# Memory keys with tokens on partitions, key rms as columns, and the halo selection inside the attention, in an eight-core hybrid encoder trunk

### What is the reference?

```python
def memory_cross_attention(h, m, w_q, w_kv, w_o, q_norm, k_norm):
    q = rms_norm((h @ w_q).reshape(B, T, X_HEADS, X_HEAD_DIM), q_norm)
    k, v = jnp.split(m @ w_kv, 2, axis=-1)
    k = rms_norm(k.reshape(B, M, X_HEADS, X_HEAD_DIM), k_norm)
    ...
    s = jnp.einsum('bthd,bmhd->bhtm', q, k).astype(jnp.float32) * (X_HEAD_DIM ** -0.5)
    p = jax.nn.softmax(s, axis=-1).astype(v.dtype)
    o = jnp.einsum('bhtm,bmhd->bthd', p, v).reshape(B, T, X_WIDTH)
    return o @ w_o

def even_mixer(...):
    q, k, v, iq, ik, iw, u = jnp.split(h @ w_in, split_pts, axis=-1)
    q = rms_norm(q.reshape(B, T, A_HEADS, A_HEAD_DIM), q_norm)
    k = rms_norm(k, k_norm)
    ya = dsa_attention(q, k, v, iq, ik, iw)     # per query the 256 keys of highest index score, 8 heads of 64
    yb = s5_mixer(u, ...)                       # complex diagonal scan, GELU, GLU
    return jnp.concatenate([ya, yb], axis=-1) @ w_out

x = x + even_mixer(rms_norm(x, norm_mix[0]), ...)
x = x + memory_cross_attention(rms_norm(x, norm_x[i]), rms_norm(mem, norm_mem[i]), ...)
x = x + conv_glu_ffn(rms_norm(x, norm_ffn[i]), ...)
```

### What was edited?

- The memory-key matmuls swap their operands: a block of 128 memory tokens is the stationary operand and a head's weights (128 columns) the moving one. Keys come out with tokens on partitions. Squares are summed along the free axis on ScalarE into one column per head, root and reciprocal act on 8 columns, one broadcast multiplication scales the keys, and 8 transposes turn them (after the attention for layer 0, inside the down projection for layer 1).
- The rms of the memory tokens and of the sparse attention's own keys are columns as well, by matmuls with one moving column. The latter is spread again through a diagonal matrix and a matmul with ones. The attention keys are scaled before the last threshold rounds, and no longer after the third scan.
- VectorE makes the selection of its own queries before the first turn of the scans 0, 3 and 2, and that of the halo queries after the maxima of the first two heads.
- The second half of the memory values and the score pairs 0 and 1 are placed between the S5 steps and behind the GLU. Half of the DMAs that spread the S5 kernel move from GpSimd's queue to SyncE's, and GpSimd's first turn of scan inputs is put behind them. The orders of the attention and of its exponentials change.

```diff
...
-            turn_back(0)
             pool.wait_ge(S("acc_full"), TILE0["u"] + 8)
             g.memset(MM[:, NG // 2:NG], 0.0).then_inc(S("mm_zero"), 1)
             feedthrough()
@@ -530,8 +538,8 @@
             pool.sem_inc(S("ks_d"), 1)
             pool.wait_ge(S("mm_zero"), 2)
             for s in range(S5L):
-                for e in range(2):
-                    shifted_kernel(pool, s, e)
+                shifted_kernel(pool, s, 1)
+            turn_back(0)
             turn_back(1)
...
-            for c in range(2):
-                ins = mm(PS[HALVES[c], 4, :], ones[HB, 0:AD], KSQ[HB, c * HALF:(c + 1) * HALF], start=True, stop=True)
+            for c in range(NBLK):
+                ins = mm(PS[:, 4, c:c + 1], KSQ[HB, c * P:(c + 1) * P], ones[HB, 0:1], start=True, stop=True)
             ins.then_inc(S("k_ms"), 1)
...
-            s5_input(3, U_LAST)
+            s5_input(3, U_LAST[:4])
             pe.wait_ge(S("xri"), 1)
+            pe.wait_ge(S("k_rms"), 3)
+            for c in range(2):
+                ins = mm(PS[HALVES[c], 4, :], ones[:, 0:AD], RDK[:, 4 * c:4 * c + 4, :].rearrange("p a b -> p (a b)"),
+                         start=True, stop=True)
+            ins.then_inc(S("k_ms"), 1)
+            s5_input(3, U_LAST[4:])
+            pe.wait_ge(S("k_ready"), 1)
             chunk_inputs(2)
...
-            def memory_keys(l, ms=range(XH)):
...
-            def memory_values(l, c):
+            def memory_keys(l, heads):
+
+                n0, t = PANEL0[f"k{l}"], TILE0[f"k{l}"]
+                for h in heads:
+                    open_panel(n0 + h)
+                    for c in range(2):
+                        if h == 0:
+                            open_acc(t + c)
+                        for k in range(KT):
+                            if h == 0 and c == 0:
+                                pe.wait_ge(S("me_g"), KT * l + k + 1)
+                            ins = mm(PS[:, BANK[t + c], h * P:(h + 1) * P], ME[l][:, k, c * P:(c + 1) * P], WB[n0 + h][:, k, :],
+                                     start=(k == 0), stop=(k == KT - 1))
+                        if h == XH - 1:
+                            ins.then_inc(S("acc_full"), 1)
+                    if l == 0 and h < XH - 1:
+                        ins.then_inc(S("k0_panel"), 1)
+
+            def memory_values(l, c, ks=range(KT)):
...
+            def turn_keys(l):
+
+                pe.wait_ge(S("kt"), 3 * l + 2)
+                for h in range(XH):
+                    for c in range(2):
+                        ins = nc.tensor.transpose(PS[:, 4 + h // 2, (h % 2) * M + c * P:(h % 2) * M + (c + 1) * P],
+                                                  KT_[:, c, h * P:(h + 1) * P], ident)
+                ins.then_inc(S("kt"), 1)
...
-            for k in range(KT):
-                pe.wait_ge(S("me_sq"), k + 1)
-                ins = mm(PS[:, 6, 0:M], ones, MSQ[:, k, :], start=(k == 0), stop=(k == KT - 1))
+            for c in range(2):
+                for k in range(KT):
+                    if c == 0:
+                        pe.wait_ge(S("me_sq"), k + 1)
+                    ins = mm(PS[:, 6, c:c + 1], MSQ[:, k, c * P:(c + 1) * P], ones[:, 0:1], start=(k == 0), stop=(k == KT - 1))
             ins.then_inc(S("me_ss"), 1)
...
-            pe.wait_ge(S("me_rms"), 1)
+            pe.wait_ge(S("me_rms"), 2)
             chunk_inputs(3)
             memory_keys(0, range(XH // 2, XH))
-
-            pe.wait_ge(S("RM"), 1)
             pe.wait_ge(S("ks"), 8)
-            for c in range(2):
-                ins = mm(PS[:, 4, c:c + 1], RM[0:1, c * P:(c + 1) * P], ones[0:1, 0:1], start=True, stop=True)
-            ins.then_inc(S("rmt"), 1)
             memory_values(0, 0)
-            memory_values(0, 1)
-
-            def memory_key_squares(l, b):
-                pe.wait_ge(S("kn_sq"), l + 1)
-                for c in range(2):
-                    ins = mm(PS[:, b + c, :], ones, KN[l][:, c * HALF:(c + 1) * HALF], start=True, stop=True)
-                ins.then_inc(S("kn_ms"), 1)
-
-            pe.wait_ge(S("bu_taken"), 2)
-            memory_key_squares(0, 6)
-            pe.wait_ge(S("rmt_taken"), 1)
-            pe.wait_ge(S("mm_in0"), S5L * 16)
-            pe.wait_ge(S("mm_in1"), S5L * 16)
...
-            pe.wait_ge(S("scanned"), 4)
...
-            ins.then_inc(S("y_full"), 1)
-
-            pe.wait_ge(S("acc_free"), TILE0["v0"] + 2)
-            pe.wait_ge(S("ys"), 2)
-            for t in range(S5L):
-                ins = nc.tensor.transpose(PS[:, 2 + t // 4, (t % 4) * P:(t % 4 + 1) * P], YS[:, t, :], ident)
-            ins.then_inc(S("yt"), 1)
 
             def score_pair(p):
 
@@ -849,6 +846,37 @@
                         if c:
                             ins.then_inc(S("s_full"), 1)
 
+            pe.wait_ge(S("bu_taken"), 2)
+            pe.wait_ge(S("k_low"), 32)
+            score_pair(0)
+            pe.wait_ge(S("acc_free"), TILE0["k0"] + 2)
+            pe.wait_ge(S("mm_in0"), S5L * 16)
+            pe.wait_ge(S("mm_in1"), S5L * 16)
...
+            memory_values(0, 1, range(2))
+            pe.wait_ge(S("scanned"), 4)
...
+            ins.then_inc(S("y_full"), 1)
+            memory_values(0, 1, range(2, 5))
+
+            pe.wait_ge(S("ys"), 2)
+            for t in range(S5L):
+                ins = nc.tensor.transpose(PS[:, t // 4, (t % 4) * P:(t % 4 + 1) * P], YS[:, t, :], ident)
+            ins.then_inc(S("yt"), 1)
+            memory_values(0, 1, range(5, KT))
...
+            score_pair(1)
             pe.wait_ge(S("acc_free"), TILE0["outy"])
             t0, n0 = TILE0["outy"], PANEL0["outy"]
             for m in range(KT):
                 n = n0 + m // 2
                 if m == 4:
-                    score_pair(1)
+                    score_pair(2)
...
 
+            near, far = range(NBLK // 2), range(NBLK // 2, NBLK)
             turn(0)
-            score_pair(2)
-            turn(1)
             pe.wait_ge(S("selected"), 1)
             spread(0)
             spread(1)
+            turn(1)
+            score_pair(3)
             turn(2)
-            score_pair(3)
+            weigh(0, near)
             turn(3)
-            weigh(0)
+            weigh(0, far)
+            halo_scores()
             turn(4)
-            weigh(2)
+            weigh(2, near)
             turn(5)
-            halo_scores()
+            weigh(2, far)
             turn(6)
-            weigh(4)
+            weigh(4, near)
             turn(7)
+            weigh(4, far)
             turn(8)
             weigh(6)
             weigh(AH)
+            pe.wait_ge(S("masked"), AH + 1)
+            turn_keys(0)
...
-            a.activation(KR[:], PS[:, 4, :], ACT.Sqrt, bias=epsc, scale=1.0 / AD).then_inc(S("k_rms"), 1)
+            a.activation(rk, PS[:, 4, 0:NBLK], ACT.Sqrt, bias=epsc, scale=1.0 / AD).then_inc(S("k_rms"), 1)
...
+            act.wait_ge(S("k_rms"), 2)
+            for c in range(NBLK):
+                ins = a.activation(RDK[:, c, :], ident, ACT.Copy, scale=rk[:, c:c + 1])
+            ins.then_inc(S("k_rms"), 1)
             chunks(0)
             halo_search(5)
+            act.wait_ge(S("k_ready"), 1)
+            act.dma_start(KI[LOW, HALF:T], KI[HB, HALF:T]).then_inc(S("k_low"), 16)
+            act.dma_start(KI[HB, 0:HALF], KI[LOW, 0:HALF]).then_inc(S("k_low"), 16)
...
+            def key_square(l, i):
+
+                c = i // XH
+                src = KT_[:, c, :] if l else PS[:, BANK[TILE0["k0"] + c], :]
+                a.activation(KT_[:, c, i % XH * P:(i % XH + 1) * P] if l == 0 else RS[:, 0:P],
+                             src[:, i % XH * P:(i % XH + 1) * P], ACT.Square, accum_out=ksum[:, i:i + 1]).then_inc(S("kt_rms"), 1)
+
+            def key_rms(l):
+
+                act.wait_ge(S("kt_rms"), 9 * l + 2 * XH)
+                for c in range(2):
+                    ins = a.activation(kf[:, XH * c:XH * (c + 1)], ksum[:, XH * c:XH * (c + 1)], ACT.Sqrt,
+                                       bias=meps[:, c:c + 1], scale=1.0 / P)
+                ins.then_inc(S("kt_rms"), 1)
+
+            def take_keys(l):
+
+                act.wait_ge(S("xk_gain"), 2)
+                act.wait_ge(S("kt"), 3 * (l + 1))
+                for b in range(2):
+                    a.activation(XK[l][:, 2 * b:2 * b + 2, :].rearrange("p a b -> p (a b)"), PS[:, 4 + b, :], ACT.Copy,
+                                 scale=gains[:, 1 + l:2 + l]).then_inc(S("xk_ready"), 1)
+
+            act.wait_ge(S("acc_full"), TILE0["k0"] + 2)
+            act.wait_ge(S("bu"), 4)
+            act.wait_ge(S("me_rms"), 2)
+            for i in range(2 * XH):
+                key_square(0, i)
+            key_rms(0)
             act.wait_ge(S("scanned"), 2)
             decays(2)
             halo_search(2)
-            act.wait_ge(S("rmt"), 1)
-            a.activation(rMT, PS[:, 4, 0:2], ACT.Copy).then_inc(S("rmt_taken"), 1)
-            halo_search(2)
-
-            def memory_key_squares(l):
```

(214 more changed lines are left out.)

76 lines of the change are left out of this document (22 added, 54 removed).

### What does the profiler show before the change?

The page is one execution under the profiler, slowest core; times in us unless marked ns, Lnnn a source line. Parts: engine busy times, 40 slices in busy tenths (PEclk is TensorE's granted clock), DMA queues, the critical chain, the costliest instruction groups (busy, mean ns, idle before and its releaser), DMA issues.

```text
span 653.5 us, 11368 instructions; the slowest of 8 cores (625.3 to 653.5 us)
## 1 busy us (share of the span) xinstructions
PE 620.9 (95%) x4571; PEld 520.9 (80%) x4571; DVE 315.2 (48%) x750; ACT 224.8 (34%) x480; POOL 172.3 (26%) x217
## 2 busy tenths in 40 slices
PE   4899999999968869999999999999999999999998
PEld 1464444587555569789999999999999499999998
DVE  4948998999898425213333331005632225444200
ACT  5232785678745433334111112111022343222100
POOL 2899899999512002001000000100001020000000
PEclk9989999999997878888888888999999999999999
DMA  8944033537753008999988884899999099999200
GB/s 249 292 98 121 1 97 96 160 100 191 156 159 115 20 1 252 340 335 308 349 254 238 244 240 146 271 284 328 325 296 298 5 283 295 290 298 294 92 15 16
DMA packets 44100, 129.93 MB, mean 199 GB/s; under 512 B 4944, under 2 KB 13616, under 8 KB 44048
## 3 DMA queue, kind: packets, MB, share of 16 engines
q1 hardware_dynamic: 39344, 124.24, 62.7%
q10 hardware_dynamic: 4064, 3.79, 2.0%
q0 software_dynamic: 640, 1.18, 1.3%
HBM read 124.74 MB, written 2.62 MB: 195 GB/s over the span
## 4 chain that ended last, share of the span: by engine, by line
PE 67%; POOL 23%; DVE 5%; issue 2%; ACT 1%; DMA 1%; SPq 0%; POOLq 0%; DVEq 0%; ACTq 0%
PE PS L574 58%; PE PS L767 2%; POOL MM L345 1%; PE PS L888 1%; PE PS L848 1%; DMA XF<-xT 1%; PE PS L900 1%; POOL CPI L490 1%; POOL WI L466 1%; DVE MS L1682 1%; POOL TBI L416 1%; POOL TBR L413 1%; POOL CPR L487 1%; POOL T L464 1%; POOL WI L465 1%
## 5 line engine op out<-in xcount | busy, mean ns | idle before, releaser
L574 PE MATMUL PS<-GX,W_many 128*128 128x132 f32 (+3 forms) x1632 | 200.7, 289 | 0.0
L574 PEld LDWEIGHTS PS<-GX,W_many 128*128 128x128 f32 x1632 | 199.5, 203 | 0.0
L552 POOL TENSOR_TENSOR SQW<-SQW 128x136 f32<-128x136 f32 x35 | 16.5, 472 | 310.9 <-ACT SQW L1281 310.7
L574 PEld LDWEIGHTS PS<-HID,W_many 128*128 128x128 f32 x672 | 78.1, 196 | 0.6 <-issue 0.6
L574 PE MATMUL PS<-HID,W_many 128*128 128x132 f32 (+2 forms) x672 | 78.3, 280 | 0.0
L1327 ACT ACTIVATE CV<-SIG,PAR 128x132 f32<-128x132 f32 (+2 forms) x52 | 25.7, 494 | 128.2 <-DVE SIG L1795 93.9
L1737 DVE TENSOR_TENSOR X<-X,PS 128x134 f32<-128x134 f32 (+3 forms) x48 | 13.9, 291 | 112.5 <-PE PS L574 112.4
L653 PE MATMUL PS<-XF,W_few 128*128 128x512 f32 x128 | 58.3, 600 | 0.0
L1795 DVE TENSOR_TENSOR SIG<-PS,RE 128x134 f32<-128x134 f32 (+1 forms) x44 | 13.0, 295 | 65.6 <-PE PS L574 65.5
L653 PEld LDWEIGHTS PS<-XF,W_few 128*128 128x128 f32 x128 | 23.2, 190 | 25.0 <-issue 24.9
L1519 DVE TENSOR_SCALAR_CACHE_REDUCE JK<-SC,INT 128x1024 bf16<-128x1024 f32 x32 | 40.9, 1278 | 1.2 <-DVE SMALL L1536 0.2
(11 more groups left out here) (352 smaller groups left out, 949.6 us busy)
## 6 DMA issues: line engine op xcount, KB each, us to landing
W_many<-panels SPq DMA_DIRECT2D x160, 512.0 KB, 6.4
W_few<-panels SPq DMA_DIRECT2D x55, 512.0 KB, 5.9
XF<-xT SPq DMA_DIRECT2D x8, 512.0 KB, 11.3
u_bounce<-UP SPq DMA_DIRECT2D x4, 512.0 KB, 2.9
US<-u_bounce SPq DMA_DIRECT2D x32, 64.0 KB, 3.0
ME<-memT SPq DMA_DIRECT2D x1, 1024.0 KB, 9.1
W_val<-panels SPq DMA_DIRECT2D x2, 512.0 KB, 6.2
ME<-memT ACTq DMA_DIRECT2D x1, 1024.0 KB, 8.8
```

The lines of the kernel that those rows point to most:

```text
L552: link(g.tensor_tensor(SQW[:, 0, :], SQW[:, 0, :], SQW[:, k, :], ALU.add))
L574: ins = mm(PS[rows, BANK[t], at0 + first:at0 + cols], w(k), x(k), start=(k == 0), stop=(k == kt - 1))
```

### What were the times without the change?

| | before |
|---|---|
| median of 3 runs | 657.32 us |
| the three runs | 657.32, 654.81 and 714.5 us |
| profiled execution, its own time | 655.36 us |
| its span (first to last instruction) | 653.5 us, on core 6 |
| spans of cores 0, 1, 6, 7 | 653.5, 653.1, 653.5, 652.4 us, granted clock 0.936 to 0.941 |
| spans of cores 2, 3, 4, 5 | 626.2, 628.2, 626.9, 625.3 us, granted clock 0.984 to 0.989 |
| busy on core 6: TensorE, VectorE, ScalarE, GpSimd | 95%, 48%, 34%, 26% |

### What happened to the run time?

New time over old: 0.9535, so faster.

The changed kernel took 651.38 us in the median of 4 executions (651.54, 652.02, 624.56, 651.22) against 656.51 us in the median of 4 before. The measured ratio is 0.9535, interval 0.9434 to 0.9636; it sets 624.56 us, in which no core had a stage of lower clock, against about 655 us, in which cores 0, 1, 6 and 7 had one in the profiled execution. A "stage" is here a stretch of some 155 to 160 us in which a core's granted clock is 0.81 instead of 1.00. This is the view of all cores of the changed kernel's profiled execution.

A forecast was written before the change was run, and what follows sets the result against it. TensorE was taken as full until about 180 us, then starved by VectorE in the attention until TensorE's own work sets the pace; 657.3 minus 9 gives about 648 us, range 636 to 660.

The forecast's parts named there:

- this lower stage keeps its place and length: Clock assumption: core 6's stretch at 0.81 from 250 to 300 us stays where it is and as long.
- its largest uncertainty: The clock: core 6 ran 250 to 300 us at 0.81 while other cores ran at 1.00.
- strongest way to the other side: Denser attention brings the 0.81 clock forward to about 200 us, costing 8.6 us; late scans cost 4 more; about 661 us.
- 9 us forecast: Whole kernel: attention ends 8 to 10 us earlier, little changes after it, so 657.3 minus 9 gives about 648.
- two waits of TensorE, together 8.8 us: Attention: TensorE's waits of 4.81 us for the first maximum and 3.96 us for a normalised head, most of the gain.
- The last scan was to be done at about 179 us: Ahead of the attention: scans come later because VectorE first selects for its own queries; last scan at about 179 us.
- the GLU to come some 4 us late: Ahead of the attention: the GLU comes some 4 us later than before, following the later scans.
- The first maximum was forecast at 182 us: Attention on VectorE: the first maxima fall at about 182 us instead of 195.05.
- The third was to come 10 us earlier: Attention on VectorE: maxima 3 and 4 come about 10 us earlier.
- TensorE's own work of 25 to 27 us: Attention, from the first maxima on: TensorE's transposes, scores and weighted sums set the pace, about 25 to 27 us.
- the relief of VectorE: Attention: wide reciprocals leave VectorE (3.35 us for attention keys, 1.75 per memory head); halo selection moves behind the first two maxima.
- Behind the attention nothing much was to change: After the attention: layer 1's squares by ones give way to eight transposes, under 1 us.

### Why was the prediction wrong?

**The outcome.** The forecast was 648 us from 657.3, within 2%; the measured ratio is 0.9535, because it sets an execution of 624.56 us against about 655. The larger part of that difference is a stage of TensorE at a mean granted clock of 0.81, which lasted 155 to 160 us and cost a core about 27 us (before: 653.3 us with it, 626.5 without, in one execution). In the profiled execution of before it fell on cores 0, 1, 6 and 7, in that of after on none. The change did not take it away: in further executions of both on one chip, 22 of 28 core pairs of the changed kernel and 34 of 44 of the kernel before had it at least once. With the stage the changed kernel's executions on the first chip took 651.22 to 652.02 us, without it 624.56 and 626.51. What the change itself does is read on cores free of the stage: 621.8 against 626.5 us on the first chip and 621.4 against 627.3 on the second, 5 to 6 us or 0.8 to 0.9%. With one stage it is 3.9 us (649.4 against 653.3) on the first chip. On the second the medians lie 7.0 us apart (646.0 and 653.0), but there many cores of the changed kernel had the stage at about 152 instead of 250 us, which alone ends a core several us earlier. That the ratio came out at 4.7% is thus chance as far as the runs show: two of six recorded executions of the changed kernel on the first chip were without a stage, and all four timings of the kernel before there, 654.81 us or more, are as long as with one.

The Trainium skill, "TensorE: Matmul & The Clock Gate", Part 1, tells of a peak-current limit that takes a whole die to 13/16 of the clock, which is 0.81, once a third core of it runs dense matmuls, and holds it there while the load lasts. The level agrees with the trace. The extent mostly does not: here pairs of cores had the stage while others of the die had not, and it ended while TensorE stayed full. Only in one execution, of 735.14 us, did the four cores of one die have a mean of 0.81 over their whole span.

**The step that failed for the time: "this lower stage keeps its place and length".** Its length held; its presence and its place did not. The forecast named the clock as its largest uncertainty, and then gave a range that had no room for an execution without the stage. The traces before showed four cores at 653 us and four at 626 us doing the same work; had all pairs been free, even the kernel before would have taken about 630 us (628.2 us of its slowest free core, and the 1.9 us by which that execution's time was above its longest span). The range should have had that as a second case: 630 less the gain. The forecast's strongest way to the other side was that the change brings the stage forward and that this costs 8.6 us. On the second chip the stage did come forward, to about 152 us on six of eight cores of one execution, ahead of the attention. It cost less there and not more: the attention at 0.81 took 31.2 to 32.5 us instead of 26.2, but the stage was no longer than the late one and ended at about 310 instead of 408 us, and those cores ended at 638.6 to 645.1 us, against 646.9 and 650.1 us with the stage at 250 us. A likely reason, not tried apart, is that the early stage covers the stretch from 170 to 190 us, in which TensorE idles and is at a low clock anyway (0.66 on core 6 of the changed kernel without a stage).

**The gain of the change: 9 us forecast, about 5 measured.** The forecast took it from two waits of TensorE, together 8.8 us, for a maximum and for a normalised head. Both went. But two new ones of together 8.5 us (2.48 and 5.99 us) came ahead of the S5 outputs, where the kernel before had none. The pieces came out differently.

- The last scan was to be done at about 179 us and the GLU to come some 4 us late. The last scan ended at 184.2 us and the GLU came 10.5 us late (mean of 8 cores). Two things were mis-sized. GpSimd's first turn of scan inputs, put behind its DMAs, made VectorE wait 5.14 us. With that turn put back in front the last scan ended at 178.1 us, the S5 outputs started at 175.9 to 178.4 us instead of 179.8 to 183.8, and cores with one stage ended 3.3 us earlier in the median (no core was free). And the three pieces of the memory values add about 8 us between the S5 steps of which only part fills waits; in one piece ahead, in TensorE's idle time of 2.5 and 6.0 us, the GLU started at 191.5 us instead of 196.4 and free cores ended 1.9 us earlier.
- The first maximum was forecast at 182 us and fell at 185.8. The third was to come 10 us earlier, and came at 203.7 us instead of 203.85, on the same core: its scores stand behind the late GLU. So the halo selection's new place was worth nothing. Put back ahead of the maxima it left free cores at 621.5 us (621.4); moved alone in the kernel before it left them at 627.6 (626.8), because the same work of VectorE, wide reciprocals included, still stood ahead of the third maximum and TensorE's wait only moved.
- That TensorE's own work of 25 to 27 us would set the pace from the first transposes on was right: the stretch took 26.2 us, against 38.0 before on core 6. But the forecast credited the relief of VectorE with it, and has no term for the new order of the attention. The measured gain rests on that order: with the attention's old order in the changed kernel the stretch took 38.4 us and free cores ended at 639.2 us, 17.8 us later. The order thus more than pays for a later start, and without it the change is a loss of 12 us against the kernel before (626.8 us beside it).
- Behind the attention nothing much was to change, and nothing did: from the start of the output projection to the end free cores took 381.8 us before and 381.3 after (means of cores 2 to 5 before, of all eight after).

**How the 11.9 us of the attention come about**, on core 6 (38.0 to 26.2 us): waits inside the stretch fall from 7.5 us (3.96 for a normalised head, 3.1 for transposed probabilities, 0.48 for the attention's output) to 0.9. One pair of scores (2.0 us) moved ahead of the stretch, and 8 transposes of the memory keys (1.05 us) joined it. That makes 7.6 us (6.6 + 2.0 - 1.0). The rest, about 4 us, is the clock. Before, the granted clock fell behind the waits, to a mean of 0.66 from 230 to 240 us: the weighted sums of one head pair took 3.68 us instead of 1.97, a set of transposes 1.94 instead of 1.06. After, such rows stand at 1.97 and 1.06 us and the granted clock is 1.00 in every stretch from 190 us on. The longer and the shorter times of one shape are those at 1.2 and at 2.4 GHz. Rows of the weighted sums, first two from before and then one from after:

```profile
233.83 3.68 PE L900 MATMUL PS<-PT,VV 128*64 128x128 f32 x32
...
240.43 1.97 PE L900 MATMUL PS<-PT,VV 128*64 128x128 f32 x32
```

```profile
235.30 1.97 PE L926 MATMUL PS<-PT,VV 128*64 128x128 f32 x32
```

This sum is worked out from the rows of two traces; that it needs the order was shown by the run with the old order, while how its parts (lookahead of the exponentials, halves of the weighted sums, place of the halo scores) share it was not tried apart. One part is read in the rows: in the old order VectorE idles 5.29 us for the halo's scores, and TensorE then waits 3.96 us for the head normalised behind them.

**What stays open.** Whether the change alters how often the stage falls on a core on the first chip is not settled: 6 of 24 pairs of cores of the changed kernel had it there, but only one execution of the kernel before shows its cores (2 of 4 pairs). On the second chip the shares were equal. Why the stage often starts at 152 us in the changed kernel, and in no profile of the kernel before, is not known. The new order was not tried in the kernel before, so what it is worth without VectorE's relief is open. The wide reciprocals and the layout of the memory keys were not undone alone.

### What carries over to other kernels?

Before a difference of some per cent is explained, list span and granted clock of every core in both traces and compare cores of like clock; here that turned 4.7% into 0.8 to 0.9%. A like mean is not enough where a stage of lower clock can start early or late: look at the clock by stretch as well. When two engines feed each other in turn, as in an attention by heads, the order of their programs can be worth more than the work taken off either: look for the instruction whose input the other engine will only make later, and move that one. Filler work belongs where the engine already waits. Here 8 us of it between the steps of a chain that was late filled waits of 1.66 and 1.37 us and lengthened the chain by more.

### What did the runs show of the hardware?

- The stage at a granted clock of 0.81 falls on pairs of cores and mostly not on all of a die. It starts at about 152 or 250 us in most of these traces (186 us on one pair, 262 to 266 us with the old order) and lasts 155 to 160 us wherever it starts; TensorE is nearly full through its later part and full after it. In the changed kernel an early stage takes a core from 621 us to between 638 and 645 us, one at 250 us to between 647 and 650 us. By their mean clock of about 0.90 some cores had two (about 665 us; before 627, 653 and 675 us for none, one and two). Most spans lie near these few levels; a few executions had whole pairs or a die at a still lower mean, up to 733 us.
- TensorE's speed behind idle time, on core 6: after a wait of 2.48 us a pair of scores took 3.12 us (1.99 us before), and after one of 5.99 us the 64 small matmuls of the S5 outputs took 3.64 us, against 1.96 us before, where no wait stood ahead of them; the granted clock from 180 to 190 us was 0.64. So the two waits of 8.5 us cost at least 2.8 us more in the work behind them.
- On core 0, memory keys as 128 moving columns instead of 256 took 7.41 us for the second two heads (the first two took 9.37), against 7.07 and 7.17 us for two heads on core 6 before; sums of squares with one moving column took 5.01 us where 256 columns had taken 3.72. The sums needed 16 products with a weight block each instead of 8 with one block of ones: 0.31 us a product against 0.47 us. So a product with one moving column cost only a third less than one with 256, and the twofold number of them made the whole dearer.
